# Prompt tokens held in SBUF through the in-projection, norms from their squares, the sample attention turned, weights laid out by tile

## The diff under test

The scratch `hTm` goes. All nine transposed token tiles are loaded once into SBUF and scaled in place by the norm's gain; seven lie in the pool that later holds `w_q`, the first two in `h` and `y`. Their sums of squares no longer come from a second load of x: ScalarE squares the transposed tokens, VectorE sums over the eight blocks of rows and TensorE sums over the partitions with a column of ones. The sample tile's attention over the cache and over the old state computes each stream's own 16 columns with the cache or the state as the stationary operand, and turns the result back, where before it multiplied zero-padded copies of the queries. The state update of the sample tile moves to a thread of its own. `w_in`, `w_out`, `w_q`, the states and the cached keys and values are laid out on the host as the tiles that are loaded; the first four slices of `w_in` have buffers of their own. The evacuated z has two staging buffers and two PSUM banks where it had four of each. `G0` goes from 214 to 170, with 12 groups of the in-projection ahead of it (14 before) and 42 behind it at 2.75 slots each (40 at 3 before). The first tile's gathers have a ring of 6 buffers, and VectorE takes 93 of its 128 additions (124 before). There is a slot table of its own for prompt tile 0.

```diff
...
-G0 = 214
+G0 = 170
...
+Z_SLOTS = (((9, 11), (14, 17), (19, 21), (24, 25), (29, 32), (36, 38))
+           + ((67, 144), (145, 146), (147, 148), (149, 150), (151, 152), (153, 154))
+           + tuple((G0 + 2 + 11 * i // 4, G0 + 3 + 11 * i // 4) for i in range(42)))
...
+W_SLOT = (0, 1, 2, 3) + (0, 1) * 7
...
-        return k < 124
+        return k > 2 and k % 4 != 3
...
+        tokens = [pool[:, i * 1024:(i + 1) * 1024].rearrange("p (k t) -> p k t", k=KC) for i in range(TILES - 2)]
+        w_slots = [pool[:, 7168:11264], pool[:, 11264:15360], ring[:, 8192:12288], ring[:, 0:4096]]
+        q_slots = [pool[:, 15360:16384]] + [ring[:, i:i + 1024] for i in (12288, 13312, 9216, 10240)]
...
+        tokens = [t[:, :].rearrange("p (k t) -> p k t", k=KC) for t in (h, y)] + tokens
+        squares = [x[:, :], w_out[:, 0, :]]
+        z_out = [gain_final[:, i * 512:(i + 1) * 512] for i in range(2)]
...
-            def scale_tokens():
-                for i in range(TILES - 2):
-                    yield 30 + 5 * i
-                    if i >= 2:
-                        eng.wait_ge(hTm_stored[i % 2], 16 * (i // 2))
-                    eng.dma_start(scaled[i % 2], dr["xT"][ORDER[i + 2]]).then_inc(xT_in[i % 2], 16)
-                    if i:
-                        store_scaled(i - 1)
-                yield 70
...
-            def store_scaled(i):
-                eng.wait_ge(xT_scaled, i + 1)
-                eng.dma_start(dr["hTm"][i], scaled[i % 2]).then_inc(hTm_stored[i % 2], 16)
...
+                    w = KC * (min((n + 1) * BANK, IN_W) - n * BANK)
+                    eng.dma_start(w_slots[W_SLOT[i]][:, 0:w], dr["w_in"][:, KC * BANK * n:KC * BANK * n + w])\
+                       .then_inc(w_slice_loaded[W_SLOT[i]], 16)
...
+                yield 20
+                for u in range(1, TILES):
+                    eng.dma_start(tokens[u], dr["xT"][ORDER[u]]).then_inc(xT_loaded[u], 16)
...
-                            if u < 2:
-                                eng.wait_ge(hTm_ready, u + 1)
-                            else:
-                                eng.wait_ge(xT_loaded[u % 2], 16 * (u // 2 + 1))
-                            if g >= 4:
-                                eng.wait_ge(z_ready, g - 3)
+                            eng.wait_ge(w_slice_loaded[W_SLOT[i]], 16 * W_TIMES[i])
+                            eng.wait_ge(tokens_ready, j + 1)
...
-                            mm = eng.matmul(bank(g % 4)[:, 0:w], hT_slots[u % 2][:, k, :], rows[:, k, :],
+                            mm = eng.matmul(bank(g % 2)[:, 0:w], tokens[j][:, k, :], rows[:, k, :],
...
+                if sample:
+
+                    yield at(j, "swT")
+                    eng.wait_ge(qkT_ready, 4)
+                    eng.wait_ge(kcT_loaded, 16)
+                    for r in range(2):
+                        half = slice(64 * r, 64 * r + 64)
+                        out = bank(6 + r).rearrange("p (q t) -> p q t", q=PAIRS)
+                        for g in range(KV):
+                            for b in range(STREAMS):
+                                own = slice(DEC * b, DEC * (b + 1))
+                                mm = eng.matmul(out[:, 2 * g:2 * g + 2, own], kcT[half, g, b, :],
+                                                qaT[half, 2 * g:2 * g + 2, own], start=True, stop=True)
+                    mm.then_inc(swT_psum, 1)
...
-                            for b in range(STREAMS):
-                                eng.matmul(out[:, 0:P], own4[half, q, b, :], kcT[half, q // 2, b, :],
-                                           start=(b == 0), stop=(b == STREAMS - 1))
+                            i = r * PAIRS + q
+                            eng.transpose(out[:, 0:P], turned[:, i * P:(i + 1) * P], ident[:, :])
                             mm = eng.matmul(out[:, P:2 * P], qaT[half, q, :], kaT[half, q // 2, 1, :],
...
+                    yield at(j, "oTr")
+                    eng.wait_ge(qTd_ready, 1)
+                    eng.wait_ge(sample_loaded, 32)
+                    for q in range(PAIRS):
+                        for b in range(STREAMS):
+                            own = slice(DEC * b, DEC * (b + 1))
+                            mm = eng.matmul(bank(2)[:, q * P + DEC * b:q * P + DEC * (b + 1)], S0[:, q, b, :], qTd[:, q, own],
+                                            start=True, stop=True)
+                    mm.then_inc(oTr_psum, 1)
...
-                        for b in range(STREAMS):
-                            eng.matmul(out, own4[:, q, b, :], S0[:, q, b, :], start=(b == 0), stop=False)
+                        eng.matmul(out, oTr[:, q * P:(q + 1) * P], ident[:, :], start=True, stop=False)
...
-                def state(hh):
-                    q = hh // 2
-                    eng.wait_ge(vm_ready, hh + 1)
-                    if hh >= 2:
-                        eng.wait_ge(S_ready, hh - 1)
-                    eng.matmul(bank(5 + hh % 2), kd[:, q * P:(q + 1) * P],
...
+                    yield at(j, "oTa")
+                    eng.wait_ge(x_std_ready, 2)
+                    heads = pT[:, 0, :, :].rearrange("p (r q) t -> p r q t", r=2)
+                    for g in range(KV):
+                        out = bank(2 + g).rearrange("p (r q t) -> p r q t", r=2, q=2)
+                        for b in range(STREAMS):
+                            own = slice(DEC * b, DEC * (b + 1))
+                            mm = eng.matmul(out[:, :, :, own], vc[:, b, g, :], heads[:, :, 2 * g:2 * g + 2, own],
+                                            start=True, stop=True)
+                    mm.then_inc(oTa_psum, 1)
...
-                        eng.wait_ge(pTm_ready, hh + 1)
-                        for b in range(STREAMS):
-                            mm = eng.matmul(out, own4[:, hh % 4, b, :], vc[:, b, g * HD:(g + 1) * HD],
-                                            start=(b == 0), stop=False)
-                        mm.then_inc(pTm_used, 1)
+                    elif r == 0:
+                        eng.matmul(bank(4)[:, q * P:(q + 1) * P], oTa[:, q * P:(q + 1) * P], ident[:, :],
...
+            def token_sums():
+                for u in range(TILES):
+                    yield (7, 53, 53, 56, 56, 56, 56, 67, 67)[u]
+                    if u == 0:
+                        eng.wait_ge(squared, 1)
+                        for k in range(KC):
+                            mm = eng.matmul(bank(3)[:, 0:1], squares[0][:, k * P:(k + 1) * P], ones[:, :], start=(k == 0),
+                                            stop=(k == KC - 1))
+                    else:
+                        eng.wait_ge(reduced, u)
+                        mm = eng.matmul(bank(3)[:, u:u + 1], diag[u % 2][:, :], ones[:, :], start=True, stop=True)
+                    mm.then_inc(ss_psum, 1)
+
             def in_projection():
...
+                        b = (g - Z_FIRST) % 2
                         out = z_out[b][:, 0:w]
-                        if g - Z_FIRST >= 4:
-                            eng.wait_ge(z_stored[b], 16 * ((g - Z_FIRST) // 4))
...
+                    eng.tensor_reduce(diag[u % 2][:, :], squares[u % 2].rearrange("p (k t) -> p t k", k=KC), AX.X, ALU.add)\
+                       .then_inc(reduced, 1)
...
-        "w_in": c(inp["w_in"][0]),
-        "w_out": c(inp["w_out"][0]),
-        "w_q": c(inp["peer_w_q"][0]),
+        "w_in": np.concatenate(w_in, 1),
+        "w_out": c(inp["w_out"][0].reshape(KC, P, D).transpose(1, 0, 2)),
+        "w_q": c(inp["peer_w_q"][0].reshape(KC, P, SIDES, P).transpose(1, 2, 0, 3).reshape(P, SIDES, KC * P)),
...
```

More of the change, by code:

```diff
@@ L147 @@
 SUM_AT, SQUARE_AT, NORM_AT = 6, 7, 10
-G0 = 214
+G0 = 170
 STEPS_ALL = TILES * CHOSEN
+SLOT = [n % RING_FIRST if n < CHOSEN else (n - CHOSEN) % RING for n in range(STEPS_ALL)]
+PRIOR, LOADS = [], []
+_last, _times = [None] * RING, [0] * RING
+for _n in range(STEPS_ALL):
+    PRIOR.append(_last[SLOT[_n]])
+    _last[SLOT[_n]] = _n
+    _times[SLOT[_n]] += 1
+    LOADS.append(_times[SLOT[_n]])
 def slot_of(j):
@@ L265, in program @@
         pool = sb("pool", [P, KC * SIDES * P])
[L266 to L271, removed]
+        w_q = pool[:, :].rearrange("p (s k n) -> p s k n", s=SIDES, k=KC)
+        tokens = [pool[:, i * 1024:(i + 1) * 1024].rearrange("p (k t) -> p k t", k=KC) for i in range(TILES - 2)]
+        w_slots = [pool[:, 7168:11264], pool[:, 11264:15360], ring[:, 8192:12288], ring[:, 0:4096]]
+        q_slots = [pool[:, 15360:16384]] + [ring[:, i:i + 1024] for i in (12288, 13312, 9216, 10240)]
         uv = [ring[:, i * 2 * D:(i + 1) * 2 * D] for i in range(RING)]
@@ L283, in program @@
         expert = sb("expert", [P, 2, CHOSEN], U32)
[L286 to L290, removed]
+        S0 = ring[:, 0:4096].rearrange("p (q b e) -> p q b e", q=PAIRS, b=STREAMS)
+        kcT = ring[:, 4096:6144].rearrange("p (k b w) -> p k b w", k=KV, b=STREAMS)
+        vc = ring[:, 6144:8192].rearrange("p (b g n) -> p b g n", b=STREAMS, g=KV)
```

(80 more changed lines are left out.)

447 lines of the change are left out of this document (206 added, 241 removed).

## What the kernel has to compute

```python
h = rmsnorm(x, norm_mix)
z = h @ w_in                                # 1024 -> 2816
qr, kr, vr, gr, qa, ka, va = split(z)       # RetNet part (8 heads of 64), attention part (8 query, 2 kv heads)
o_ret, new_state = retention(rope(qr), rope(kr), vr, state)      # the 8 streams each bring a 64 x 64 state a head
o_att = sliding_attention(rope(qa), rope(ka), va, cache, sinks)  # the 8 streams each bring 128 cached keys
x = x + concat(silu(gr) * groupnorm(o_ret), o_att) @ w_out
h = rmsnorm(x, norm_ffn)
q = (h @ w_q).reshape(T, 8, 2, 128)         # product-key router: 16 "sides" of 128
s1, i1 = top_k(q[:, :, 0] @ keys_0, 16); s2, i2 = top_k(q[:, :, 1] @ keys_1, 16)
sc, eidx = top_k(all pair sums, 16)         # 8 heads x 16 = 128 experts of 16,384 for each token
x = x + sum_k softmax(sc)_k * gelu(h . u[eidx_k]) * v[eidx_k]
y = rmsnorm(x, norm_final)
```

## The kernel as it stood

| what | value |
|---|---|
| time, median of 3 runs (range) | 3450.23 us (3449.23 to 3464.35) |
| profiled execution: its own time / its span | 3455.48 us / 3453.7 us |
| first and last expert gather issued | 265.0 us and 3428.3 us |
| busy over the span: PE, VectorE, ScalarE, GpSimd | 81%, 66%, 37%, 41% |
| DMA: bytes, mean rate | 1352.16 MB, 392 GB/s |
| of it the queue of the gathers | 1208.03 MB, 85.0% of the engines' span |
| rate from 1000 to 2000 us / from 265 to 1050 us, by stretches | 414 / 339 to 421 GB/s |
| chain of waits of the first 330 us, shares | PE at the in-projection (L726) 22.3%, DMA of `w_in` 19.3%, PE at the router's queries (L917) 8.7% |

### Its profile

One profiled execution on the slowest core, in us unless ns is written; L12 is line 12 of the kernel. 1 busy time (PEld: TensorE's weight loads), 2 busy tenths in 40 slices (PEclk: granted clock), 3 DMA queues, 4 the chain that ended last, 5 costly groups with the idle time before them and its releaser, 6 DMA issues.

```text
span 3453.7 us, 30135 instructions
## 1 busy us (share of the span) xinstructions
PE 2784.1 (81%) x9042; PEld 1399.9 (41%) x9042; DVE 2274.4 (66%) x5216; ACT 1287.6 (37%) x3794; POOL 1426.3 (41%) x1180
## 2 busy tenths in 40 slices
PE   5797768744897889788878887988798888977777
PEld 2663325422462345244524442454345334622222
DVE  0247656794677667766876787678667866775544
ACT  2113311132434443444345334433444444343333
POOL 1103332242464346435534554455345444643332
PEclk8899889877999999999999999999999999999999
DMA  9659989898999999999999999999999999999998
GB/s 317 236 187 385 363 352 378 343 389 326 416 421 419 411 409 421 416 408 413 421 416 396 421 421 412 396 421 421 418 398 421 417 415 406 421 421 421 421 422 343
DMA packets 240244, 1352.16 MB, mean 392 GB/s; under 512 B 31168, under 2 KB 54336, under 8 KB 91328
## 3 DMA queue, kind: packets, MB, share of 16 engines
q0 software_dynamic: 165888, 1208.03, 85.0%
q1 hardware_dynamic: 67120, 132.10, 10.5%
q10 hardware_dynamic: 7072, 10.10, 0.9%
HBM read 1328.78 MB, written 22.28 MB: 391 GB/s over the span
## 4 chain that ended last, share of the span: by engine, by line
DMA 41%; PE 29%; DVE 11%; ACT 9%; issue 7%; SPq 2%; POOL 0%; ACTq 0%; DVEq 0%
DMA ring_sb<-uv,expert_sb 37%; PE psum L942 16%; PE psum L726 6%; DVE ring_sb L1433 5%; DVE y_sb L1468 4%; DMA pool_sb<-w_in 2%; PE psum L917 2%; ACT diag_sb L1075 2%; ACT weight_sb L1069 1%; DMA pool_sb<-w_q 1%; ACT L1067 1%; ACT weight_sb L1067 1%; ACT front_sb L1005 1%; SPq L691 1%; PE psum L872 1%
## 5 line engine op out<-in xcount | busy, mean ns | idle before, releaser
L942 PE MATMUL psum<-ring_sb,diag_sb 128*128 128x512 f32 x3716 | 1826.8, 625 | 472.3 <-ACT diag_sb L1075 471.6
L545 POOL DMA_INDIRECT ring_sb<-uv,expert_sb x1152 | 1399.7, 1215 | 1903.7 <-PE psum L942 1320.9
L1433 DVE SCALAR_TENSOR_TENSOR ring_sb<-ring_sb,h_sb 128x1024 f32<-128x1024 f32 x1152 | 1408.3, 1223 | 757.9 <-DMA ring_sb<-uv,expert_sb 747.7
L942 PEld LDWEIGHTS psum<-ring_sb,diag_sb 128*128 128x128 f32 x3716 | 667.6, 195 | 1426.0 <-ACT diag_sb L1075 822.9
L1067 ACT ACTIVATE weight_sb<-weight_sb 128x1 f32<-128x1 f32 x1152 | 232.5, 202 | 1617.1 <-DVE ring_sb L1433 1616.2
L726 PE MATMUL psum<-pool_sb 128*128 128x512 f32 (+1 forms) x864 | 376.8, 591 | 142.1 <-issue 88.3
L1075 ACT ACTIVATE diag_sb<-ident_sb,weight_sb 128x128 f32<-128x128 f32 x929 | 372.9, 401 | 72.5 <-PE psum L942 42.7
L1468 DVE SCALAR_TENSOR_TENSOR y_sb<-ring_sb,weight_sb,y_sb 128x1024 f32<-128x1024 f32 x214 | 274.6, 1283 | 159.3 <-ACT weight_sb L1069 159.3
L1069 ACT ACTIVATE weight_sb<-weight_sb,gate_sb 128x1 f32<-128x1 f32 x1152 | 339.2, 294 | 37.4
L917 PEld LDWEIGHTS psum<-front_sb,pool_sb 128*128 128x128 f32 x2176 | 278.7, 194 | 120.1 <-issue 94.3
L917 PE MATMUL psum<-front_sb,pool_sb 128*128 128x128 f32 x2176 | 282.2, 277 | 27.6 <-DMA pool_sb<-w_q 26.5
(11 more groups left out here) (161 smaller groups left out, 1422.9 us busy)
## 6 DMA issues: line engine op xcount, KB each, us to landing
pool_sb<-w_in SPq DMA_DIRECT2D x15, 2048.0 KB, 13.2
pool_sb<-hTm SPq DMA_DIRECT2D x42, 512.0 KB, 8.0
ring_sb<-uv,expert_sb POOLq DMA_INDIRECT x1152, 12.2
pool_sb<-w_q SPq DMA_DIRECT2D x12, 1024.0 KB, 11.5
front_sb<-z SPq DMA_DIRECT2D x8, 1408.0 KB, 10.7
z<-pool_sb SPq DMA_DIRECT2D x40, 256.0 KB, 9.6
pool_sb<-w_q SPq DMA_DIRECT2D x4, 2048.0 KB, 38.9
x_sb<-x SPq DMA_DIRECT2D x9, 512.0 KB, 8.3
```

What stands on the lines that cost most here:

```text
L545: eng.indirect_dma_start(out=uv[n % RING], out_offset=None, in_=dr["uv"], in_offset=bass.IndirectOffsetOnAxis(ap=expert[:, j % 2, k:k + 1] ...
L942: mm = eng.matmul(bank(b + half), diag[d % DIAGS][:, :], uv[n % RING][:, D + half * BANK:D + (half + 1) * BANK], start=first, stop=last)
L1433: eng.scalar_tensor_tensor(out=u, in0=u, scalar=1.0, in1=h[:, :], op0=ALU.mult, op1=ALU.mult, accum_out=weight[:, k:k + 1]).then_inc(dot_r ...
```

## Measured

Run time went down by 2.9%.

The changed kernel took 3353.26 us, median of 4 runs (3347.99 to 3360.72). The kernel before took 3449.73 us beside it (4 runs, 3441.55 to 3464.35). The ratio is 0.971, 95% interval 0.9692 to 0.9729: 97 us or 2.9% faster.

The account below looks back on a forecast made before the run. The prediction took a serial front up to the first gather, then gathers limited by the DMA engines, as the bound. It summed 3450 - 62 (front) - 41 (hTm loads) = 3347 us, 8 in 10 between 3285 and 3395.

Parts of the forecast that it names:

- 62 us from the front: Stretch up to the first gather: w_in waits and second x load 30, attention and state update 25, fewer in-projection groups 7.
- What bounds it: Whole kernel: a serial front of 265.0 us, then 1152 DMA-limited gathers; about 170 us lost early; steady tiles don't change.
- w_in waits in the front: Front, 64 us of waits in all: four buffers and no second load of x take away about 30 us.
- Attention and state update: Front, sample tile: turning the masked products and moving the state update aside gain 25 us.
- Two fewer groups ahead of the first gather: Front: two fewer in-projection groups before the first gather give 7 us.
- The hTm bytes: Gather stage: 33 hTm loads of 0.5 MB go, 17 MB, 41 us at 413 GB/s.
- Waits behind w_in against two staging buffers: Gather stage: TensorE's waits behind 31.2 us w_in loads go; ScalarE's z-store waits and six ring buffers cancel that.
- The strongest way to be slower: Gather stage: z stores queue behind weight loads, ScalarE stalls 5 us in 42 groups, 210 us; 3557 us; slower 0.03.

## Review

### Why the prediction was right in total, and where its terms were wrong

The kernel became 97 us faster, from 3450 to 3353 us. In the profiled runs the front ahead of the first gather is 43.3 us shorter, the first 256 expert steps 56.5 us, and nothing later moved. The main cause in both halves is that an engine waits less for transfers:

- In the front TensorE idles 26.1 us in place of 60.8, while its work fell only from 204.2 to 195.6 us. Ahead of its first product with the cached keys it waited 52.2 us for w_in before and not at all after. This is read from the two traces; no run takes this part of the change back alone.
- In the first 256 steps the token reloads are gone and the weights come in long rows. With the reloads of the tokens put back the kernel took 3388.3 us, 30 more; with w_in alone by rows 3372.3 us, 12 more. VectorE's wait for the weights that ScalarE makes between its copies of z was 117.5 us in the first 128 steps before and is 69.2 after; it is 108.2 with the reloads back and 96.9 with w_in by rows.

The forecast was 3347 us, as 62 us from the front and 41 from the gather stage. The total came out within 6 us, and that is in good part luck: the front gave 43 in place of 62 and the gather stage 56.5 in place of 41, and within the front one term was too small and two had no gain behind them.

- **What bounds it.** The forecast said: a front in series, then gathers limited by the DMA engines, with about 170 us lost in the first steps to other traffic and stalls, and steady tiles unchanged. That held. The last 895 gathers take the same time to within 1 us.
- **w_in waits in the front, 30 us forecast.** Too small. TensorE's idle time ahead of the first product with the cached keys went from 52.2 to 7.0 us, 45 us: 18 us of it by the end of the sample tile's in-projection (51.4 us in place of 70.8), and the rest in a wait of 27.0 us behind that, for the slice of w_in of the next tile, whose first half group stood ahead of the attention and now stands within it. The layout of w_in has no part in it (with w_in by rows the first gather comes at 222.1 us in place of 221.7). The four buffers, the missing second load of x and that new order were not separated.
- **Attention and state update, 25 us forecast.** This step failed. From the first product with the cached keys to the first query product it is 93.3 us before and 93.6 after, although the in-projection within it fell from 17.6 to 4.2 us of TensorE. The products themselves are less work, 27.9 us for 39.9, but everything in that stretch but the in-projection came to 77.7 us of TensorE for 70.2: the results are turned back, the sums of squares are new there, and the mean granted clock is 0.71 for 0.96. How much is due to each was not separated. The stretch is on TensorE's path: with the full-width products multiplied beside the turned ones the kernel took 3418.0 us, 64 more, and the first gather came at 283.1 us. That run prices the full-width products at half the clock, where they cost 61 us; it does not show that turning them gained anything.
- **Two fewer groups ahead of the first gather, 7 us forecast.** This step failed as well. A group of 8 matmuls of 512 columns takes TensorE 7.1 us in the front, so two are 14 us and not 7, and the in-projection behind the first product with the cached keys did fall, from 47.7 to 41.0 us. But five and a half of the groups now stand at the end of the front, 36.6 us of TensorE for 26.1, with two waits for w_in (15.1 us together) for one of 8.7, and from the end of the queries to the first gather it is now 43.3 us in place of 29.3: 14 us given back. ScalarE copies z in order, and the routing's copies stand behind the in-projection's. With two groups moved earlier the tail shrank by 11.7 us and the stretch ahead of the queries grew by 7.1, and the kernel took 3351.2 us, the same.
- **How the front adds up.** 55.2 us up to the first product with the cached keys, nothing from there to the queries (-0.4), 2.5 in the queries, and 14.0 given back behind them: 43.3.
- **The hTm bytes, 41 us forecast.** The forecast counted 33 loads; the kernel before has 39 behind its first gather, 20 MB, which at its 413 GB/s are an estimated 50 us. Bringing 35 of them back costs 30 us: the DMA engines were not full there. Over gathers 1 to 129 their share rose from 0.93 to 0.96 and the rate from 370 to 384 GB/s when the loads were back.
- **Waits behind w_in against two staging buffers, forecast to cancel.** They did not: the gather stage gained 56.5 us. What was missed is the layout. A w_in load lands in 9.6 us where it took 31.2, and in 17.1 us in the changed kernel with the rows put back, so the layout is about a third of that difference; and the load of w_q no longer holds the issuing engine for 30.4 us. That hold cost VectorE a wait of 38.4 us at the border of the sample tile's steps, and with that load alone by tile the kernel before took 3438.6 us (ratio 0.9936), 22 us less.
- **How the gather stage adds up.** In the profiled runs gathers 1 to 257 take 855.3 us before and 798.8 after. In the changed kernel the reloads add 30.5, w_in by rows 16.2 and w_q by rows 8.9 to them: 55.6 of the 56.5. By the timed runs the same three are 30, 12 and 3 us, 45 in all, each with about 10 of uncertainty, so the close match is no proof that nothing else counts. w_q by rows costs 8.9 us in the changed kernel and 8.6 in the kernel before by the traces, 3 and 22 by the timed runs; the changed kernel starts that load 30 to 43 us ahead of the border, but whether it is worth less there stays open.
- **The strongest way to be slower** (each z group stalls ScalarE by 5 us, 3557 us) did not come: ScalarE's waits for the z stores are 32 us in all between 222 and 698 us.

Left open: how much of the 30 us is bytes and how much is the queue; what the four w_in buffers, the missing second load of x, the order of the groups and the state update's move are each worth; and whether the smaller ring of the first tile and VectorE's 93 additions in place of 124 count. The last is a rival that was not tried: the gathers of the first 128 steps waited 327.4 us for VectorE's additions to free their buffers before, and 94.4 us for these and 184.2 us for TensorE's after.

### What to carry to other kernels

Look at how long each transfer holds the engine that issues it, and at what stands behind it in that queue: the same 8 MB took 30.4 us to issue in rows of 2 KB and 2.8 us in rows of 16 KB, and the engine that paid was VectorE, which waited for a small table issued after it. What such a hold costs depends on the kernel, so test it in the kernel as it stands, not only in the one it came from. In a serial front, split the time of the engine that heads it into work and waits before giving a gain to a removed product: here most of the front's gain was waits (34.7 of 43.3 us), and the stretch with the removed products did not shrink. Price a removed product at the clock that its stretch will have, and count the work that is moved to make room: groups moved to the end of a serial front brought their own waits.

### What was not expected of the hardware

TensorE's granted clock fell while the engine was busy without a gap. TensorE in the kernel after, in stretches of 4 us (start:end, length, PE busy and instructions, clock, DMA share, GB/s):

```profile
...
48.00:52.00 4.00, 4.00 (x15) 1.00 1.07 444
52.00:56.00 4.00, 4.00 (x35) 0.78 1.01 430
56.00:60.00 4.00, 4.00 (x20) 0.50 1.00 426
...
80.00:84.00 4.00, 1.89 (x9) 0.50 0.00 0
84.00:88.00 4.00, 4.00 (x20) 0.50 0.00 0
88.00:92.00 4.00, 4.00 (x20) 0.50 0.01 2
...
96.00:100.00 4.00, 4.00 (x20) 0.50 0.95 410
100.00:104.00 4.00, 4.00 (x13) 0.75 0.97 412
104.00:108.00 4.00, 4.00 (x31) 1.00 0.51 215
...
```

Up to 52 us the engine multiplied 128 by 512 columns, at 2.4 GHz. With the stream of turned products of 32 columns, which leaves no idle time in these rows, the clock went to 1.2 GHz (0.50), and it stayed there through a stretch with gaps (68 to 84 us, 8.6 of 16 us busy) and then through the 64 instructions of 16 columns from 83.3 to 97.0 us, 374 ns each, again without a gap. It rose between 100 and 104 us, after 16 instructions of 128 columns (96.8 to 100.4 us) and with the first ones of 512 columns of the next in-projection group. Narrow products are not the whole of it: the products with the cached keys of 128 columns kept the full clock in the kernel before (272 ns, 2 us behind products of 512 columns), and ran at half of it, also without a gap, with the same shape put back in the changed kernel (417 ns). What decides between the two levels stays open. The Trainium skill (TensorE: Matmul & The Clock Gate, "Why this matters for your kernels") asks to keep TensorE busy and without idle gaps for the full clock. These rows differ from that: no gap, and half the clock. So the 32 turned products with the old state took 13.7 us, while the 32 masked ones in the kernel before take 8.9 us (3.42 and three times 1.84), most of them at the full clock; for these, turning saved nothing on TensorE.
